# Expert loop: token rows gathered with the selection stationary, then transposed

## The diff under test

The normalised tokens are split once, ahead of the loop, into fp32r high parts (ScalarE) and low parts (GpSimd). In each round `select` is stationary and moves 512 columns of both parts: `rows0` ahead of slot 22 and `rows1` ahead of slot 27 give the gathered tokens, one a partition. ScalarE copies them to `x_gathered`. Ahead of slots 30 and 31 TensorE transposes them to where the old gather wrote. The gather of the first round stays. The order of the two banks is changed to match.

```diff
-ROUND_TR = ["ST0", "ST1"] + [f"act{j}" for j in range(NB - 1)] + ["hs0", f"act{NB - 1}", "hs1"]
+ROUND_TR = ["ST0", "ST1", "act0", "act1", "act2", "rows0", "act3", "rows1", "act4", "hs0", "act5", "hs1"]
...
+            pool.wait_ge(s_xh, NT)
+            pool.wait_ge(s_tr, TR_AT[1, "hs", 1] + 1)
+            for q in range(NT):
+                nc.gpsimd.tensor_tensor(xnl[:, q, :], xn[:, q, :], xnh[:, q, :].bitcast(F32), ALU.subtract).then_inc(s_xl, 1)
...
+            act.wait_ge(s_tr, TR_AT[1, "logitsT", 0] + 1)
+            for q in range(NT):
+                nc.scalar.activation(xnh[:, q, :], xn[:, q, :], ACT.Copy).then_inc(s_xh, 1)
...
                 for i in range(SEG):
                     round_split(act_split, act, i, r)
+                    if i in (22, 27):
+                        c = (i - 22) // 5
+                        n = TR0 + ROUND_TR.index(f"rows{c}")
+                        nc.scalar.activation(xg[:, c * 512:(c + 1) * 512], written(f"rows{c}"), ACT.Copy).then_inc(s_trf[n % 2], 1)
...
+                def rows(c):
+                    b = tr_bank_r(r, f"rows{c}")
+                    pe.wait_ge(s_S, r + 2)
+                    pe.wait_ge(s_xl, NT)
+                    cs = slice(c * 512, (c + 1) * 512)
+                    for q in range(NT):
+                        mm(b, S[:, q, :], xnh[:, q, cs], start=(q == 0), stop=False)
+                        i = mm(b, S[:, q, :], xnl[:, q, cs], start=False, stop=(q == 1))
+                    i.then_inc(s_tr, 1)
+                def rows_turned(c):
+                    b = tr_bank_r(r, f"hs{c}")
+                    pe.wait_ge(*freed(TR0 + ROUND_TR.index(f"rows{c}"), r))
+                    transposes(b, [xg[:, (4 * c + k) * P:(4 * c + k + 1) * P] for k in range(4)])
...
+                    if i in (22, 27):
+                        rows((i - 22) // 5)
                     if i == 30:
-                        pe.wait_ge(s_S, r + 2)
-                        gather(tr_bank_r(r, "hs0"), 0)
+                        rows_turned(0)
                     if i == 31:
                         turn(5)
-                        gather(tr_bank_r(r, "hs1"), 1)
+                        rows_turned(1)
```

More of the change, by code:

```diff
@@ L331, in trunk @@
         ysl = at("y_slots_lo", [P, D], F32R, a_yl)
-        S = at("select", [P, NT, P], F32, a_att)
+        S = at("select", [P, NT, P], F32R, a_att)
+        xnh = at("x_normed_hi", [P, NT, D], F32R, a_hT + 8192)
+        xnl = at("x_normed_lo", [P, NT, D], F32R, a_v)
+        xg = at("x_gathered", [P, D], F32, a_q + 4096)
         ST = at("selectT", [P, SEQ], F32R, a_att + 1024)
@@ L441, in trunk @@
         s_fin = sem("out_ready")
+        s_xh, s_xl = sem("x_normed_hi_ready"), sem("x_normed_lo_ready")
         R_TR = len(ROUND_TR)
@@ L1560, in hi_taken @@
                     his[0] += 1
-                    assert [w for w in ROUND_TR if w[:2] != "ST"][his[0] - 1] == name
+                    assert [w for w in ROUND_TR if w[:2] not in ("ST", "ro")][his[0] - 1] == name
                     dve.wait_ge(s_thi, r * (2 + NB) + (THI0 + his[0]))
@@ L1897, in gather @@
                     for q in range(NT):
-                        i = mm(b[:, kk * P:(kk + 1) * P], xn[:, q, k * P:(k + 1) * P], S[:, q, :],
+                        i = mm(b[:, kk * P:(kk + 1) * P], xn[:, q, k * P:(k + 1) * P], S[:, q, :].bitcast(F32),
                                start=(kk == 0 and q == 0), stop=(kk == 3 and q == 1))
@@ L1966, in _ @@
                         for q in range(NT):
-                            transposes(tr_bank_r(r, f"ST{q}"), [S[:, q, :]])
+                            transposes(tr_bank_r(r, f"ST{q}"), [S[:, q, :].bitcast(F32)])
                     if i in (7, 13, 19, 25):
```

## What the kernel has to compute

```python
def moe_swiglu(h, router_w, wg, wu, wd):
    hf = h.reshape(-1, dm)                      # 256 tokens x 1024
    logits = hf @ router_w
    top_vals, top_idx = lax.top_k(logits, TOP_K)
    top_w = jax.nn.softmax(top_vals, axis=-1)
    gates = jnp.sum(jax.nn.one_hot(top_idx, N_EXPERTS) * top_w[..., None], axis=1)
    y = jnp.zeros_like(hf)
    for e in range(N_EXPERTS):
        y = y + gates[:, e:e + 1] * swiglu(hf, wg[e], wu[e], wd[e])
    return y
```

## Where the time went without the edit

| what | value |
| --- | --- |
| time, median of 3 | 1573.72 us (1573.23 to 1574.18) |
| the profiled execution's own time | 1574.63 us |
| its span | 1572.9 us |
| TensorE busy, whole span | 1485.0 us (94%) |
| VectorE / ScalarE busy, whole span | 1230.5 us (78%) / 915.3 us (58%) |
| in the stretch 800 to 900 us: TensorE, VectorE, ScalarE busy | 99.66, 87.59, 73.20 us |
| in the same stretch: granted TensorE clock, DMA share | 1.00, 0.90 |

### Profiler output for the unedited kernel

One profiled execution on the slowest core, in us unless ns is written; L12 is line 12 of the kernel. 1 busy time (PEld: TensorE's weight loads), 2 busy tenths in 40 slices (PEclk: granted clock), 3 DMA queues, 4 the chain that ended last, 5 costly groups with the idle time before them and its releaser, 6 DMA issues.

```text
span 1572.9 us, 23224 instructions
## 1 busy us (share of the span) xinstructions
PE 1485.0 (94%) x8684; PEld 1254.9 (80%) x8684; DVE 1230.5 (78%) x1392; ACT 915.3 (58%) x952; POOL 26.5 (2%) x60
## 2 busy tenths in 40 slices
PE   5799998899997999997899999999999999999996
PEld 5588877899996888775688888888888888888885
DVE  5988876466455787865887988879888898898986
ACT  5234654434334345633677767777777677777774
POOL 0000100000000000100000000000000000000000
PEclk9899999899998999997999999999999999999998
DMA  6344336355254442442798998989989889899893
GB/s 237 118 146 161 125 132 225 112 187 184 89 216 160 174 156 74 166 181 106 271 367 324 367 351 320 381 331 350 347 323 385 331 338 355 320 382 356 310 366 131
DMA packets 76638, 391.49 MB, mean 249 GB/s; under 512 B 28320, under 2 KB 28448, under 8 KB 29728
## 3 DMA queue, kind: packets, MB, share of 16 engines
q1 hardware_dynamic: 74960, 389.71, 65.7%
q10 hardware_dynamic: 1616, 0.92, 0.2%
HBM read 386.80 MB, written 1.05 MB: 247 GB/s over the span
## 4 chain that ended last, share of the span: by engine, by line
PE 79%; DVE 10%; ACT 4%; issue 3%; SPq 3%; DMA 1%; POOL 0%; DVEq 0%; ACTq 0%; POOLq 0%
PE psum L1623 24%; PE psum L1625 24%; PE psum L1624 24%; PE psum L1639 3%; DVE w_lo L533 3%; SPq L615 2%; ACT w_hi L527 2%; PE psum L1898 1%; DMA w_raw<-in_stream 1%; DVE hsT_lo L1178 1%; PE psum L1914 1%; PE psum L1915 1%; PE psum L1727 1%; ACT square_out L764 0%; ACT prob L902 0%
## 5 line engine op out<-in xcount | busy, mean ns | idle before, releaser
L533 DVE TENSOR_TENSOR w_lo<-w_raw,w_hi 128x2048 fp32r<-128x2048 f32 x270 | 614.4, 2289 | 184.4 <-ACT w_hi L527 183.3
L527 ACT ACTIVATE w_hi<-w_raw 128x2048 fp32r<-128x2048 f32 x270 | 513.8, 1912 | 305.5 <-PE psum L1625 263.0
L1623 PE MATMUL psum<-w_hi,hsT_hi 128*128 128x512 f32 (+1 forms) x512 | 188.8, 369 | 5.7 <-issue 5.7
L1625 PE MATMUL psum<-w_lo,hsT_hi 128*128 128x512 f32 (+1 forms) x512 | 186.7, 365 | 0.0
L1624 PE MATMUL psum<-w_hi,hsT_lo 128*128 128x512 f32 (+1 forms) x512 | 186.6, 365 | 0.0
L1623 PE MATMUL psum<-w_hi,hT_hi 128*128 128x512 f32 x384 | 156.5, 408 | 14.9 <-DVE w_lo L533 9.4
L1624 PE MATMUL psum<-w_hi,hT_lo 128*128 128x512 f32 x384 | 151.9, 396 | 0.0
L1625 PE MATMUL psum<-w_lo,hT_hi 128*128 128x512 f32 x384 | 151.8, 395 | 0.0
L533 DVE TENSOR_TENSOR w_lo_more<-w_raw,w_hi_more 128x2048 fp32r<-128x2048 f32 x56 | 128.0, 2286 | 22.3 <-ACT w_hi_more L527 22.3
L1623 PE MATMUL psum<-hT_hi,w_hi 128*128 128x256 f32 x416 | 120.1, 289 | 0.8 <-DVE act_ff L1402 0.8
L1624 PE MATMUL psum<-hT_hi,w_lo 128*128 128x256 f32 x416 | 119.3, 287 | 0.0
(11 more groups left out here) (365 smaller groups left out, 2720.9 us busy)
## 6 DMA issues: line engine op xcount, KB each, us to landing
w_raw<-in_stream SPq DMA_DIRECT2D x326, 1024.0 KB, 5.9
w_raw_more<-in_stream SPq DMA_DIRECT2D x40, 1024.0 KB, 7.2
x_tok<-in_x SPq DMA_DIRECT2D x1, 1024.0 KB, 5.0
uT_lags<-uT_by_lag SPq DMA_DIRECT2D x64, 16.0 KB, 1.9
zT_by_lag<-uT_lags SPq DMA_DIRECT2D x64, 16.0 KB, 1.8
out_trunk<-out_tok SPq DMA_DIRECT2D x2, 512.0 KB, 2.7
s_direct<-s_direct_lags SPq DMA_DIRECT2D x40, 16.0 KB, 2.0
s_b_raw<-in_s_b SPq DMA_DIRECT2D x2, 256.0 KB, 7.0
```

The costliest lines, as they stand in the source:

```text
L527: nc.scalar.activation(split_of(seg, i)[0], raw_of(seg, i), ACT.Copy).then_inc(s_hi, 1)
L533: nc.vector.tensor_tensor(l_, raw_of(seg, i), h.bitcast(F32), ALU.subtract).then_inc(s_lo, 1)
L1623: mm(out, lh, rh, start=start, stop=False)
L1625: return mm(out, lh, rl, start=False, stop=stop)
```

## Forecast, written ahead of the run

TensorE, busy 99.66 of every 100 us, sets the loop's time. A 1.45 us saving against 1.9 us of new matmuls loses 0.45 us a round, 3.6 us in eight rounds: 1577.5 us, between 1570 and 1581.

## Measured

Slower: a run takes 0.86% more time than it did.

The changed kernel takes 1586.64 us (median of 6 runs, 1585.4 to 1589.77) against 1573.47 us of the kernel before beside it: a ratio of 1.0086, 95% interval 1.0076 to 1.0097. It is 13.2 us slower.

What follows compares the result with a forecast made beforehand.

Steps and rivals of the forecast that it cites:

- the new matmuls count in full: Ahead of slots 22 and 27: eight added 512-column matmuls, 0.237 us each, cost TensorE 1.9 us a round.
- ScalarE's copies fit its gaps: In the expert loop: the two ScalarE row copies, some 0.6 us each, fit its gaps.
- what the old gather cost: Two blocks a round in the expert loop: the first lasts 1.95 us, the second 1.81 us.
- The forecast of 1.1 us less work of TensorE a round: Expert loop, by TensorE's work alone: 3.76 - 0.72 - 1.9 = 1.1 us gained a round.
- TensorE now arrives 1.6 us sooner and waits for the same 847.9: Before the second block: hsT_lo still ends at 847.86, so TensorE's wait grows from 0.28 to about 1.9 us.
- the second block's 1.45 us: Second gather block: four transposes replace it, and 1.81 - 0.36 = 1.45 us is the only gain left a round.
- 0.45 us had been forecast: Each round of the loop: 1.45 us gained against 1.9 us of new matmuls, 0.45 us lost.
- the forecast wait of 1.9 us: TensorE's wait before the second block, for the bank VectorE empties with hsT_lo; grows from 0.28 to about 1.9 us.
- a few tenths: Before the loop: making the high and low parts once may cost a few tenths.
- The strongest counter-case: Splits around slot 30 come sooner, bank free: 1.1 plus 0.28 us gained a round, about 1563 us; faster given 0.18.

## Review

### Why the prediction was wrong

The forecast was 1577.5 us, 3.6 us slower, with a range up to 1581; measured were 1586.64 us, 13.2 us slower. The direction and half of the mechanism were right, the size was not.

**The main cause: the change took work from TensorE in places where it then waits, and added work in places where it doesn't.** The old gather was two blocks of small matmuls near the end of a round, ahead of slots 30 and 31 (a slot is one streamed block of weights, 2.85 us of TensorE), where each next step waits for results that VectorE takes out of PSUM behind a weight split. When ScalarE and VectorE did these small take-outs ahead of the splits in slots 29 to 31, and nothing else was changed, the changed kernel fell from a ratio of 1.0086 to 0.9943 (1564.67 us), and its round from 101.39 to 98.30 us. With that order the change makes a round 0.79 us shorter than the old kernel's 99.09 us; with the order as it was, its waits cost 3.09 us a round against 0.87 us before. So -0.79 + 2.22 = +1.43 us a round: 10.0 us in the seven rounds between the marks of the traces, and 11.4 us in eight by estimate, if the eighth is like them.

**Right: the new matmuls count in full.** Eight matmuls of 512 columns were put at 1.9 us a round. In the trace a block of four takes 0.93 us (836.68 to 837.61), 1.86 us for both. With them cut to a sixteenth of their columns (two matmuls of 128 in place of eight of 512) the round fell by 1.62 us, and the kernel to 1575.48 us.

**Right: ScalarE's copies fit its gaps.** With the copies cut to 8 columns the kernel took 1587.92 us, no less than with them.

**A size was off: what the old gather cost.** The prediction put its two blocks at 1.95 + 1.81 = 3.76 us a round. They are 1.70 + 1.71 = 3.41 us, measured in the old kernel with the take-outs first. The 1.95 us was the listed duration of the first block; slot 30 started 2.00 us after it, and 0.3 us of that was a wait, which didn't appear because the profile models the ends of matmuls and shows no idle time. The second block took 0.1 us longer behind its own wait than without one. The forecast of 1.1 us less work of TensorE a round was for this reason too high; it is 0.79 us.

**The step that failed: "TensorE now arrives 1.6 us sooner and waits for the same 847.9", with the second block's 1.45 us kept.** The prediction let slot 30 start early behind the shortened first block, had TensorE wait ahead of the second block for one take-out, `hsT_lo` (the low part of the next round's tokens), and kept all that the second block saves. It put the waits for other take-outs at nothing. But slot 30 needs the transposed activations of `act4`, which VectorE had out at 844.24 in the kernel before, 0.15 us ahead of slot 30. TensorE therefore stopped for 1.41 us one step sooner than forecast, and slot 30 ended 4.86 us after slot 29, as before. ScalarE's next split waits for that end, VectorE's split for ScalarE's, and the take-out of `act5`, which slot 32 needs, comes behind both: from the end of slot 30 to slot 32 this chain takes 856.18 - 851.27 = 4.91 us. Of the second block's 1.45 us only 0.4 us was left: from the end of slot 29 to slot 32 it was 10.18 us before and is 9.77 us after. 0.4 us kept against 1.9 us added is the 1.4 to 1.5 us lost in a round, where 0.45 us had been forecast.

With the take-out of `act4` alone put ahead of the split, slot 30 did start early and TensorE waited 2.05 us ahead of the second block, much as the prediction had it. The wait before slot 32 went too, and the one round of seven at full clock took 100.6 us, 0.8 us less than in the changed kernel: the two waits are one chain. But in the other six the granted clock fell after that wait, and a round took about 102.1 us. So the forecast wait of 1.9 us could itself have cost clock, which the prediction didn't price.

**A term was missed: "a few tenths" for the parts made before the loop.** GpSimd's two subtractions of 2.3 us run while VectorE works out the routing, on which the start of the loop hangs. A cast of 12 elements took 2.15 us in place of 0.17 us, and slot 3 of the first round came 2.1 us later. With GpSimd's part taken out the cast took 0.17 us and the kernel 1583.21 us, a ratio of 1.0069 against 1.0086: about 2.7 us, with intervals that overlap a little. The steps held up in these runs are casts, copies and a `tensor_scalar`; memsets at the same time still took 0.06 us. By the Trainium skill, page "SBUF — State Buffer", section "Who interferes with whom", VectorE and GpSimd share a pair of ports that one instruction holds to its end, and copies, casts and `tensor_scalar` can want it. The trace agrees: each stretched step ends with one of GpSimd's subtractions.

**What the traces leave open.** The later start (2.1 us) and seven longer rounds (10.0 us) put the changed kernel 12.1 us behind at slot 3 of the eighth round. From there to the end of the span it is 1.4 us shorter, 1583.6 - 1477.5 = 106.1 us against 1572.9 - 1465.4 = 107.5 us. In the trace of the kernel before, TensorE waits 1.64 us ahead of the second gather block of that round (0.28 us in the round shown), and the last matmuls run 0.43 us apart (granted clock 0.79 on the mean from 1557 to 1561 us), after the change 0.23 us apart (1.00 from 1569 to 1573 us). So the two spans differ by 10.7 us, the medians by 13.2 us. The traced execution of the kernel before (1574.63 us) is slower than its median, and that of the changed kernel (1585.4 us) is the fastest of six; whether other executions end in the same way is not shown.

**The strongest counter-case was real, but in another kernel.** The prediction said that with the bank free in time the kernel would take about 1563 us. With the take-outs first it took 1564.67 us. But the old kernel gains from this order as well, and takes 1565.62 us: most of that gain is the order's, not the change's. With this order in both, the change saves 0.79 us a round, but in the traces its loop begins 5.5 us later (slot 3 at 770.7 against 765.2).

### What to carry to other kernels

Before work is taken from the bounding engine, list every operand that its next steps read, and the time at which each is ready in the trace. A saving ends at the first operand that is just in time, and the delay can return one step later, since other engines hang on the engine that waited. Small results that the bounding engine waits for belong ahead of long work that runs slots in advance: here this order alone was worth 0.5% to the old kernel, 0.87 us a round, more than the 0.79 us that the change saved in TensorE's work.

### What the runs showed that was not expected

- A block of sixteen small matmuls followed at once by other work took 1.70 us; with an operand that was late it took 2.0 us, and the profile showed no idle time. The distance between starts tells more than the listed waits.
- With the take-out of `act4` alone put first, TensorE's granted clock fell after a wait of 2.05 us in all rounds but one (0.66 on the mean of the next 5 us, matmuls 0.43 in place of 0.23 us apart), and after one of 2.06 us it didn't. The fall cost 1.5 us in a round. What decides between the two was not tried.
- A cast of 12 elements on VectorE took 2.15 us beside a GpSimd subtraction of 2.34 us, and 0.17 us without it. TensorE's clock then came back later as well, which is about half of the loop's delay of 2.1 us.
